# Weights awaited singly, later x behind the first weight, and two halo steps moved

## What was changed

- TensorE's program takes weight pieces with `held`, which gives the piece without waiting, and waits for each piece at its first use. The key projection of the first part runs channel blocks 0 to 3 for one head, then for the other, before it goes on with both by turns.
- SyncE waits for the first weight piece before it issues the x pairs from channel block 6 on.
- The halo's squares are added by one `tensor_reduce` on VectorE, over a strided view, behind the rotary of head 2; GpSimd's four halving steps go. TensorE's use of the sum moves from behind head 2 to behind head 3.
- ScalarE moves the halo's V out of PSUM at head 6, ahead of `attend(0, 2)`, where it did so at head 7, behind `attend(0, 3)`.

```diff
@@ -515,6 +515,11 @@
         pe.wait_ge("w", n)
         return m.wb[:, n % NBUF, :]
 
+    def held(*key):
+        n = len(b.pieces)
+        b.pieces.append(key)
+        return ("w", n), m.wb[:, n % NBUF, :]
+
     def piece(it, *key):
 
         b.piece_at[(it,) + key] = len(b.pieces)
@@ -642,8 +647,8 @@
     def normal(it):
         return lambda i, k: ("h", it, i, k)
 
-    def keys_step(out, wk, hf, k):
-        for g in range(2):
+    def keys_step(out, wk, hf, k, groups=(0, 1)):
+        for g in groups:
             pe.wait_ge("raw", hf, k)
             mm = e.matmul(out[g], wk[g][:, k, :], m.hT[:, hf, k, :], start=k == 0, stop=k == 15)
             if k == 15:
@@ -677,22 +682,31 @@
         mm.then_inc(*made("C", 0, hf))
 
     def qkv_first():
-        wk = [columns_of("in", 8), columns_of("in", 9)]
+        landed, wk = zip(*[held("in", 8 + g) for g in range(2)])
+        wk = [w.rearrange("p (k c) -> p k c", c=128) for w in wk]
         keys = [take("k", 0, g, 0) for g in range(2)]
         sums = []
         for hf in range(2):
             sums.append(take("R", 0, hf))
             pin("R", 0, hf)
-        for k in range(16):
+        for g in range(2):
+            pe.wait_ge(*landed[g])
+            for k in range(4):
+                keys_step(keys, wk, 0, k, (g,))
+        square_pair(sums[0], 0, 0)
+        for k in range(4, 16):
             keys_step(keys, wk, 0, k)
-            if k % 2 and k >= 3:
+            if k % 2:
                 square_pair(sums[0], 0, (k - 3) // 2)
         square_pair(sums[0], 0, 7)
-        wv = [weights("v", q).rearrange("p (k c) -> p k c", c=256) for q in range(2)]
+        landed, wv = zip(*[held("v", q) for q in range(2)])
+        wv = [w.rearrange("p (k c) -> p k c", c=256) for w in wv]
         for i in range(2):
             out = take("v", 0, i)
             for j in (2 * i, 2 * i + 1):
                 for k in range(16):
+                    if j == 0 and k % 8 == 0:
+                        pe.wait_ge(*landed[k // 8])
                     mm = value_step(out, j, wv, 0, k)
             mm.then_inc(*made("v", 0, i))
         scales = take("C", 0, 1)
@@ -716,9 +730,11 @@
                 mm = value_step(out, j, wv, 1, k)
         mm.then_inc(*made("v", 0, 3))
         spent(2)
-        wq = [columns_of("in", h) for h in range(2)]
+        landed, wq = zip(*[held("in", h) for h in range(2)])
+        wq = [w.rearrange("p (k c) -> p k c", c=128) for w in wq]
         for hf in range(2):
             for h in range(2):
+                pe.wait_ge(*landed[h])
                 project([("q", 0, h, hf)], wq[h], lambda i, k: m.hT[:, hf, k, :], lambda i, k: ("h", 0, hf, k))
                 if hf == 0 and h == 0:
                     token_scales(scales, 1)
@@ -729,8 +745,8 @@
         for h in range(2, 8):
             project(both("q", 0, h), columns_of("in", h), h_of, normal(0))
             spent()
-            if h == 2:
-                token_sums(("RH",), [(m.accH, ("halo sum", 3))], 128)
+            if h == 3:
+                token_sums(("RH",), [(m.accH, ("halo sum",))], 128)
             if h == 4:
                 for g in range(2):
                     project([("kh", g)], columns_of("in", 8 + g), lambda i, k: m.hH[:, k, :], lambda i, k: ("hh", k), N=128)
@@ -1196,6 +1212,10 @@
         for h in range(2, 8):
             for hf in range(2):
                 q_rope(0, h, hf)
+            if h == 2:
+                for i in range(4):
+                    dve.wait_ge("halo sq", i)
+                e.tensor_reduce(m.accH, m.sqH.rearrange("p (c t) -> p t c", t=128), AX.X, ALU.add).then_inc(*dve.tick("halo sum"))
             if h == 3:
                 dve.wait_ge("rstd", 0, "halo")
                 for c in range(16):
@@ -1847,10 +1867,10 @@
             e.activation(m.sqH[:, i * 512:(i + 1) * 512], m.xf[:, i * 512:(i + 1) * 512], AF.Square).then_inc(*act.tick("halo sq", i))
         rsqrt(("RH",), m.rstdH, product("RH")[:, 0:128], None, "rstd", 0, "halo")
         for h in range(3, 8):
+            if h == 6:
+                values_out(0, 4, 8, [8])
             if h >= 4:
                 attend(0, h - 4)
-            if h == 7:
-                values_out(0, 4, 8, [8])
             if h >= 3:
                 for c in range(4 * (h - 3), min(16, 4 * (h - 2))):
                     act.wait_ge("mem", c)
@@ -2265,9 +2285,6 @@
         for h, hf in ((1, 0), (0, 1), (1, 1)):
             q_rope(0, h, hf)
         weights(2)
-        for i in range(4):
-            pool.wait_ge("halo sq", i)
-        halving("halo sum", m.sqH, (1024, 512, 256, 128), m.accH)
         for h in range(2, 8):
             weights()
             for hf in range(2):
@@ -2518,6 +2535,8 @@
         e.dma_start(out=m.small, in_=d.small).then_inc(*sp.landed("small", 0, "small"))
         for hf in range(2):
             for c in range(0, 16, 2):
+                if (hf, c) == (0, 6):
+                    sp.wait_ge("w", 0)
                 x_pair(m.xT[:, hf, c:c + 2, :], hf, c, HW, "x", 0, hf)
         tables(0)
         for c in range(0, 16, 2):
```

## The computation

```python
def rms_norm(t, g):
    tf = t.astype(jnp.float32)
    y = tf * lax.rsqrt(jnp.mean(tf * tf, axis=-1, keepdims=True) + RMS_EPS)
    return (y * g.astype(jnp.float32)).astype(t.dtype)
...
h = rms_norm(x, g_mix[l])
z = h @ w_in[l]                                  
q, k, v, cu, cb, cc, gl = jnp.split(z, IN_SPLITS, axis=-1)
q = apply_rope(q.reshape(b, s, N_Q_HEADS, HEAD_DIM), cos, sin)
k = apply_rope(k.reshape(b, s, N_KV_HEADS, HEAD_DIM), cos, sin)
v = v.reshape(b, s, N_KV_HEADS, HEAD_DIM)
y_attn = windowed_gqa_sink(q, k, v, sink[l]) @ w_attn_out[l]
y_conv = (cb * short_conv_centred(cc * cu, conv_w[l])) @ w_conv_out[l]
x = x + (g_a * y_attn + g_c * y_conv) @ w_o[l]
x = x + memory_cross_attention(rms_norm(x, g_cross[l]), rms_norm(mem, g_mem[l]), ...)
x = x + (jax.nn.silu(hf @ w_gate[l]) * (hf @ w_up[l])) @ w_down[l]
```

## Baseline

| what | value |
|---|---|
| time, median of 3 runs | 3328.52 us (3319.69 to 3435.44) |
| the profiled execution's own time | 3319.45 us |
| its span on the slowest core | 3318.4 us (all cores 3306.1 to 3318.4) |
| TensorE busy | 3174.4 us (96%) |
| VectorE busy | 2110.2 us (64%) |
| ScalarE busy | 1055.2 us (32%) |
| GpSimd busy | 1261.3 us (38%) |
| granted TensorE clock, mean of that core | 0.986 |

### Its profile

The page is one execution under the profiler, slowest core; times in us unless marked ns, Lnnn a source line. Parts: engine busy times, 40 slices in busy tenths (PEclk is TensorE's granted clock), DMA queues, the critical chain, the costliest instruction groups (busy, mean ns, idle before and its releaser), DMA issues.

```text
span 3318.4 us, 50560 instructions; the slowest of 8 cores (3306.1 to 3318.4 us)
## 1 busy us (share of the span) xinstructions
PE 3174.4 (96%) x15419; PEld 1467.4 (44%) x15419; DVE 2110.2 (64%) x3169; ACT 1055.2 (32%) x1974; POOL 1261.3 (38%) x1269
## 2 busy tenths in 40 slices
PE   6799999999999999999999999999999999999995
PEld 3355444444344444444444444444434444444442
DVE  5755565576766657576557655657676665757667
ACT  3234322236422222222313433223552222222223
POOL 4644133243533424243245422333443442424234
PEclk9899999999999999999999999999999999999997
DMA  8434545583355555555693345557435665666655
GB/s 195 96 64 77 90 83 94 86 187 64 64 91 104 99 102 102 101 97 95 122 250 68 64 71 89 83 89 184 73 70 113 123 115 99 122 137 128 130 93 143
DMA packets 118211, 353.22 MB, mean 106 GB/s; under 512 B 13120, under 2 KB 17600, under 8 KB 117952
## 3 DMA queue, kind: packets, MB, share of 16 engines
q0 software_dynamic: 73296, 260.11, 46.5%
q1 hardware_dynamic: 44656, 89.88, 8.5%
HBM read 584.85 MB, written 25.17 MB: 184 GB/s over the span
## 4 chain that ended last, share of the span: by engine, by line
PE 84%; DVE 6%; issue 4%; DMA 2%; ACT 2%; POOL 2%; DVEq 0%; POOLq 0%; ACTq 0%
PE ps L981 60%; PE ps L570 16%; DMA arena<-wp 2%; DVE arena L1524 1%; DVE arena L1638 1%; PE ps L891 1%; POOL arena L2192 1%; PE ps L839 1%; PE ps L1013 1%; PE ps L632 1%; PE ps L639 1%; DVE arena L1517 1%; PE ps L623 1%; ACT ps L2036 1%; PE ps L586 0%
## 5 line engine op out<-in xcount | busy, mean ns | idle before, releaser
L981 PE MATMUL ps<-arena 128*128 128x512 bf16 x10416 | 2258.1, 379 | 22.9 <-ACT ps L2036 12.1
L981 PEld LDWEIGHTS ps<-arena 128*128 128x128 bf16 x10416 | 1014.7, 98 | 1265.0 <-issue 53.1
L2180 POOL DMA_DIRECT2D arena<-wp x508 | 282.5, 556 | 1426.4 <-PE ps L981 1038.5
L570 PE MATMUL ps<-arena 128*128 128x512 bf16 (+1 forms) x2656 | 593.4, 382 | 35.4 <-ACT arena L1761 14.8
L2036 ACT ACTIVATE ps<-ps 128x512 f32<-128x512 f32 x242 | 141.1, 583 | 913.9 <-PE ps L981 814.2
L570 PEld LDWEIGHTS ps<-arena 128*128 128x128 bf16 x2656 | 260.8, 99 | 349.6 <-issue 60.5
L1576 DVE TENSOR_TENSOR ps<-ps,arena 128x512 f32<-128x512 f32 x162 | 112.9, 698 | 404.3 <-PE ps L981 404.0
L2448 POOL TENSOR_TENSOR arena<-arena 128x512 f32<-128x512 f32 x160 | 212.4, 1348 | 178.0 <-ACT arena L2045 99.1
L1517 DVE TENSOR_TENSOR arena<-arena 128x1024 bf16<-128x1024 bf16 (+1 forms) x242 | 254.5, 1070 | 10.7 <-DMA arena<-wp 10.6
L1638 DVE TENSOR_TENSOR arena<-ps,arena 128x512 f32<-128x512 f32 x320 | 210.1, 683 | 68.4 <-PE ps L981 62.3
L2045 ACT ACTIVATE arena<-ps 128x512 f32<-128x512 f32 x242 | 141.1, 598 | 158.4 <-PE ps L981 158.4
(11 more groups left out here) (180 smaller groups left out, 2499.6 us busy)
## 6 DMA issues: line engine op xcount, KB each, us to landing
arena<-wp POOLq DMA_DIRECT2D x484, 512.0 KB, 5.3
arena<-xT SPq DMA_DIRECT2D x48, 512.0 KB, 22.6
arena<-xT SPq DMA_DIRECT2D x64, 256.0 KB, 6.7
arena<-kept SPq DMA_DIRECT2D x64, 256.0 KB, 4.0
outT<-arena SPq DMA_DIRECT2D x64, 256.0 KB, 3.7
kept<-arena SPq DMA_DIRECT2D x32, 256.0 KB, 10.4
arena<-wp POOLq DMA_DIRECT2D x24, 256.0 KB, 5.0
arena<-cs SPq DMA_DIRECT2D x4, 576.0 KB, 30.5
```

The costliest lines, as they stand in the source:

```text
L570: mm = e.matmul(out[i][:, 0:N], w[:, k0 + k, :], rhs(i, k), start=k == 0, stop=k == KC - 1)
L981: mm = e.matmul(out, w[:, k, :], m.moving(quad, name, k), start=k == 0 and name in ("M1", "M5"), stop=k == n - 1, skip_group_check=True)
L2180: e.dma_start(out=m.wb[:, i % NBUF, 0:ne], in_=d.wp[PIDX[pieces[i]], :, 0:ne]).then_inc(*event)
```

## Timing with the edit

New time over old: 0.9953, so close to no change.

The changed kernel takes 3313.73 us, the median of 16 runs (3299.89 to 3825.5); the kernel before, timed beside it, takes 3324.38 us (3315.12 to 3622.49). The two medians lie 10.7 us apart; the ratio is 0.9953 with a 95% interval of 0.994 to 0.9967: 15.6 us less, between 11 and 20.

The account below looks back on a forecast made before the run. TensorE was taken to bound the kernel, busy 3174.4 of 3318.4 us. Start 1 to 2, gate nothing, halo squares 8 to 9 and halo V 9 to 11 made 18 to 22 us of 3328.5: 3308 us, range 3294 to 3324.

Parts of the forecast that it names:

- Start: First matmul waits for both key weights until 18.56 us; single waits give about 1 us, value weights another 1: 1 to 2.
- gains at the keys and at V: Four matmuls run while the second key weight comes, about 1 us; value weights give another 1 us of the 2.16.
- The gate: At the start, it holds back x that arrives only after 19 us anyway; nothing expected of it.
- Halo squares: TensorE's 6.05 us wait for GpSimd's four steps goes, and 32 matmuls behind ran about 2 us long: 8 to 9 us.
- the price of the reduction on VectorE: At the halo squares, one VectorE reduction of 2048 columns should take 2.3 us (1.75 us for 1536).
- The wait goes: At the halo's token sum, moved one head (7 us of matmuls) later: TensorE's 6.05 us wait for GpSimd goes.
- Halo V: TensorE's 14.83 us bank wait and 1.9 us slowness behind it; 5 us wait at memory sum returns: 9 to 11 us.
- The strongest way to the other side: Gate leaves DMA queue short, x comes later, reduction delays VectorE's ropes and halo scaling; waits return elsewhere: about 3332 us.

## Review

### Why the prediction came out as it did

Forecast were 18 to 22 us less and a time of 3308 us. The median of the changed kernel is 3313.73 us, 10.7 less than before; its seven runs at 3299.9 to 3302.1 us lie 18.5 us below the eight of the kernel before at 3315.1 to 3320.2. The forecast's time started from 3328.52 us, the median of three runs, where 16 runs have 3324.38, and the changed kernel's median falls on runs of 3313.67 and 3313.79 us, with cores 0 and 1 at a mean clock of 0.981 to 0.983 where the others have 0.988 or more. The main cause of the outcome is that two waits of TensorE were removed, which had stood in an otherwise full stream: the wait for the halo's squares, whose edit alone brings TensorE 7.5 us sooner to the 208 us mark, and the wait for halo V's bank, whose edit alone brings it 5.6 us sooner (6.7 us counted from the first score block). The single waits alone bring 1.5 us. All together bring 16.9 us, 2.3 more than the three alone add up to, and no run says where these come from. The total lies inside the forecast although two of its terms, measured alone, lie below theirs, so that it fits is in part luck.

**Start, forecast 1 to 2 us.** The size was right, with 1.5 us measured for the single waits alone; the way was not. The forecast saw gains at the keys and at V, where 0.6 us came of it, and overlooked the first two q heads: on the slowest core the profile puts a wait of 4.9 us there down to VectorE, and the forecast has no term for it. Awaiting the two q weights singly brings TensorE past that place 6.2 us sooner. Putting only that wait back into the changed kernel makes it 5.1 us late there, which shows that the releaser was the weight. Nor was it foreseen that most of it is lost again 25 us later (1.8 of 6.2 us are left at the halo's sum): with the single waits alone, TensorE's wait for the halo's sum grew from 6.0 to 9.7 us, since, by the releasers in the profile, the ropes (the rotary steps) on VectorE and GpSimd set that time. A gain and a loss were both overlooked, and they nearly cancelled: the size was right by luck.

**The gate (x from channel block 6 on held back until the first weight is there), forecast nothing.** Right as far as it was measured. With single waits and no gate the first matmul starts at 12.9 us, in the changed kernel with it at 12.7, and the points up to 68 us are within 0.5 us. The changed kernel without its gate was not run.

**Halo squares, forecast 8 to 9 us: the 6.05 us wait for GpSimd's sum goes, and so do some 2 us of slow matmuls behind it.** Nearly right, 7.5 us alone (8.4 at the first score block): 4.9 us in front of the sum and 3.2 behind it, where core 7's clock rose from 0.53 to 1.00. The step that failed is the price of the reduction on VectorE: taken from a reduction over neighbours, 2.3 us, it was 3.60 us over the strided view; read over neighbours it took 2.29 us. "The wait goes" held for the edit alone, where 1.1 us is left; beside the single waits 3.8 us are left, because TensorE comes sooner and VectorE does not. The Trainium skill, in "SBUF — State Buffer", section "Door 1: The DMA port swizzle (why `[64,N]` ≈ `[32,N]`)", says that SBUF is read in lines of 16 bytes and that accesses which each cross to a new line pay for it; elements 512 bytes apart do so. The two rows, 3.60 and 2.29 us for the same 2048 elements, agree.

**Halo V, forecast 9 to 11 us: a wait of 14.83 us and 1.9 us of slow matmuls go, and 5 us of waiting for GpSimd's memory sum come.** These terms add up to 11.7 us, above the stated range. The wait did go, and the memory sum did take part of it back, but the size was too high: 5.6 to 6.7 us were measured. The mis-sized term is what comes back, and the way was another: most of it stands behind ScalarE, and only 1.1 us behind GpSimd itself. Measured in the changed kernel are 1.1 us for a bank that VectorE empties, 5.0 us for one that ScalarE empties, 1.1 us for GpSimd, and 32 matmuls in 9.03 instead of 7.07 us behind them; the forecast had counted those 2 us as won. Of the 14.8 and 1.9 us given up, 9.2 are taken again (1.1, 5.0, 1.1 and 2.0), and 7.5 remain, near the 6.7. With the additions of the memory sum cut from 9.3 to 2.9 us, the stretch became 5.9 us quicker, so it is GpSimd's work that takes them, in the main by holding up one of VectorE's small steps: 4.34 us instead of 0.57. ScalarE's exponentials stand behind that step, and the bank behind them: with the short sum TensorE's wait for it fell from 5.0 to 1.4 us. The collision is no product of the change. The kernel before has it too (4.31 us), within the 14.8 us for halo V's bank, since ScalarE moved halo V out only behind the same exponentials. The Trainium skill, in "SBUF — State Buffer", section "Who interferes with whom", states that a VectorE instruction with two SBUF inputs contends with a GpSimd instruction that reads SBUF, and that one with at most one SBUF input, outside the 2-port perf modes, does not. The rows agree for the two-input steps, 4.34 and 2.12 us. For one input they decide less: the 0.17 us step between them started just before GpSimd's next addition, and the same step took 0.57 us when it started inside a GpSimd instruction of the short-sum kernel. No run here shows whether it was in a 2-port mode.

**The strongest way to the other side**, that the waits return behind other names, happened in part: in front of the halo's sum 3.8 us stand under VectorE's name, and behind the first score block 5.0 us under ScalarE's. They took back part of the gain and not all of it; the DMA queue did not run short: on core 7 the mean busy share of the DMA engines is 0.97 to 1.04 in every stretch of 4 us from 4 to 40 us with the gate, as it is in the kernel before.

### What to carry to other kernels

Before a wait is counted as gained, look up when the next thing that TensorE needs will be ready by the other engines' own chains: of the 6.2 us that the single waits gave at the q heads, 1.8 were left at the next meeting point, and the wait there had grown. A name behind a wait is an inference: look at the same wait on all cores (here five of eight named the weight and three VectorE), and where the code awaits several things, check the one that was issued last (here a weight, issued when its buffer came free). On GpSimd, place long additions where VectorE has no small steps on the path, those with two operands above all.

### What the runs showed of the hardware

- A VectorE addition of 128x4 elements took 4.34 us while GpSimd added 128x2048 elements in 4.51 us, and ended with it; with GpSimd's instruction at 256 columns it took 0.57 us.
- A VectorE TENSOR_SCALAR of 128x4 elements took 0.57 us when it started inside a GpSimd TENSOR_SCALAR of 128x384, and ended with it; just ahead of a GpSimd addition it took 0.17 us.
- A VectorE reduction of 128x2048 f32 to 128x128 took 3.60 us with elements 512 bytes apart and 2.29 us with neighbours.
- Behind two waits of 5.0 and 1.1 us, 32 matmuls of 128x512 took 9.03 us instead of 7.07; the granted clock of core 7 was 0.59 in the mean from 155 to 160 us, near the lower of its two levels (1.2 of 2.4 GHz), and 1.00 from 160 us on.
- A pair of cores can lose clock for some 160 us (0.81 in every 4 us stretch looked at from 44 to 184 us on core 1, with 32 matmuls in 8.58 us instead of 7.07) in an execution whose other six cores run as usual. It put those two 10 to 15 us behind core 7 and, as the metric is the slowest core, this execution at 3313.67 us instead of 3299.9 to 3302.1.
